# A state-space rotation in two chunks with one phase table, and the end of the mixer in another order

**Trace summary.** How to read it: one execution, slowest core, us unless ns; L and a number is a source line. 1 busy time by engine, 2 the same in 40 slices (tenths; PEclk the granted TensorE clock), 3 DMA queues, 4 the chain that set the end, 5 groups by cost and what they waited for, 6 DMA issues and landing times.

```text
span 1726.5 us, 24076 instructions
## 1 busy us (share of the span) xinstructions
PE 1655.7 (96%) x9104; PEld 1442.2 (84%) x9104; DVE 1356.6 (79%) x1157; ACT 1058.9 (61%) x988; POOL 258.1 (15%) x315
## 2 busy tenths in 40 slices
PE   6989899999999989799999999999999999999997
PEld 6979888999899988588888888888888888888885
DVE  6997466445589756788998987988988988978986
ACT  6545435433546442576776776776776767767775
POOL 2977500000365740000000000000000000000000
PEclk9989999999999999899999999999999999999998
DMA  7433344555444324799999999999999999999992
GB/s 204 156 98 99 106 165 158 189 179 194 155 149 137 98 91 142 268 370 339 363 357 349 359 362 345 350 370 340 349 367 342 356 364 344 356 352 358 352 373 108
DMA packets 236818, 453.77 MB, mean 263 GB/s; under 512 B 12890, under 2 KB 86906, under 8 KB 236746
## 3 DMA queue, kind: packets, MB, share of 16 engines
q1 hardware_dynamic: 235861, 451.51, 73.8%
q0 software_dynamic: 608, 1.21, 0.3%
q10 hardware_dynamic: 277, 0.08, 0.0%
HBM read 451.72 MB, written 1.05 MB: 262 GB/s over the span
## 4 chain that ended last, share of the span: by engine, by line
PE 73%; DVE 14%; POOL 6%; issue 4%; ACT 2%; DMA 1%; SPq 0%; DVEq 0%; ACTq 0%; POOLq 0%
PE bank L1355 22%; PE bank L1357 21%; PE bank L1356 21%; PE bank L1351 6%; DVE conv_acc L1054 3%; DVE raw_lo L889 2%; PE bank L1635 1%; DVE arena L1019 1%; DVE unit_lo L1186 1%; POOL arena L511 1%; ACT unit_hi L801 1%; POOL arena L512 1%; DMA arena<-in_w_in 1%; DVE arena L1008 1%; POOL arena L530 1%
## 5 line engine op out<-in xcount | busy, mean ns | idle before, releaser
L1186 DVE TENSOR_TENSOR unit_lo<-arena,unit_hi 128x2048 fp32r<-128x2048 f32 x336 | 764.2, 2289 | 126.7 <-ACT unit_hi L801 125.7
L801 ACT ACTIVATE unit_hi<-arena 128x2048 fp32r<-128x2048 f32 x336 | 643.9, 1919 | 214.0 <-PE bank L1357 214.0
L1355 PE MATMUL bank<-unit_hi,picked_hi 128*128 128x512 f32 x896 | 354.8, 396 | 1.7 <-DVE unit_lo L1186 1.6
L1357 PE MATMUL bank<-unit_hi,picked_lo 128*128 128x512 f32 x896 | 350.0, 391 | 0.0
L1356 PE MATMUL bank<-unit_lo,picked_hi 128*128 128x512 f32 x896 | 349.3, 390 | 0.0
L1355 PE MATMUL bank<-hT_hi,raw_hi 128*128 128x256 f32 x960 | 280.1, 292 | 18.3 <-DVE raw_lo L889 12.3
L1356 PE MATMUL bank<-hT_lo,raw_hi 128*128 128x256 f32 x960 | 275.4, 287 | 0.0
L1357 PE MATMUL bank<-hT_hi,raw_lo 128*128 128x256 f32 x960 | 275.3, 287 | 0.0
L889 DVE TENSOR_TENSOR raw_lo<-arena,raw_hi 128x2048 fp32r<-128x2048 f32 x83 | 198.1, 2391 | 98.1 <-ACT raw_hi L579 97.3
L1355 PEld LDWEIGHTS bank<-hT_hi,raw_hi 128*128 128x128 f32 x960 | 188.1, 196 | 22.4 <-issue 16.3
L1355 PEld LDWEIGHTS bank<-unit_hi,picked_hi 128*128 128x128 f32 x896 | 168.4, 188 | 38.1 <-DVE unit_lo L1186 4.6
(11 more groups left out here) (318 smaller groups left out, 1893.0 us busy)
## 6 DMA issues: line engine op xcount, KB each, us to landing
arena<-in_moe_w_gate SPq DMA_DIRECT2D x112, 1024.0 KB, 7.0
arena<-in_moe_w_up SPq DMA_DIRECT2D x112, 1024.0 KB, 7.1
arena<-in_moe_w_down SPq DMA_DIRECT2D x112, 1024.0 KB, 6.8
arena<-in_w_in SPq DMA_DIRECT2D x42, 1024.0 KB, 5.0
arena<-in_ffn_w_gate SPq DMA_DIRECT2D x11, 1024.0 KB, 5.2
arena<-in_ffn_w_up SPq DMA_DIRECT2D x11, 1024.0 KB, 5.2
arena<-in_ffn_w_down SPq DMA_DIRECT2D x11, 1024.0 KB, 4.9
arena<-in_w_o SPq DMA_DIRECT2D x8, 1024.0 KB, 4.8
```

The source lines that it names most:

```text
L801: act.activation(unit_hi[:, q], unit_raw[:, r], ACT.Copy).then_inc(g["split_hi"], 1)
L1186: dve.tensor_tensor(unit_lo[:, q], unit_raw[:, r], unit_hi[:, q].bitcast(F32), ALU.subtract).then_inc(g["split_lo"], 1)
L1355: pe.matmul(o, lhs_hi, rhs_hi, start=first, stop=False)
L1357: return pe.matmul(o, lhs_lo, rhs_hi, start=False, stop=last)
```

**Old kernel.**

- time, median of 3 (lowest to highest): 1727.18 us (1724.81 to 1728.6)
- profiled execution: its own time / its span: 1728.31 / 1726.5 us
- busy share TensorE, VectorE, ScalarE, GpSimd: 96%, 79%, 61%, 15%
- mean granted TensorE clock, share of full: 0.984
- one low part of a unit, VectorE (line 889), mean: 2.39 us
- one high part of a unit, ScalarE (line 579), mean: 1.91 us
- chain that ended last: TensorE, VectorE, GpSimd: 73%, 14%, 6%

**Reference program.**

```python
h = rmsnorm(x, g_mix[l])
proj = h @ w_in[l] + b_in[l]
q, k, v, fz, u, cz, gz = jnp.split(proj, SPLITS, axis=-1)
att = fox_attention(q, k, v, log_sigmoid(fz))     # scores + F[t] - F[s], F = cumsum of the log forget gate
ssm = s5_ssm(u, ...)     # x[t] = a_bar * x[t-1] + b_bar @ u[t], complex; y = Re(C x) + D u; gelu; GLU
conv = conformer_conv(cz, ...)     # GLU, causal depthwise conv of 31 taps, LayerNorm, silu
gates = jax.nn.sigmoid(gz).reshape(B, L, N_BRANCH, D)
merged = gates[:, :, 0] * (att @ w_att_out[l]) + gates[:, :, 1] * (ssm @ w_ssm_out[l]) + gates[:, :, 2] * (conv @ w_conv_out[l])
x = x + merged @ w_o[l]
```

**Patch.**

- The phase table holds all eight state tiles over 128 steps, is made once per layer, and serves both chunks of 128 steps. Each scan runs in two chunks; between them the last state of the first chunk is multiplied by the 128-step rotation and carried into the second.
- f_right is made by ScalarE, not by VectorE.
- VectorE does rotation and scan of pair 2 ahead of the second row maxima, and rotation 3 ahead of the second reciprocal. TensorE makes the inputs of pair 3 a gate unit earlier.
- y of the second half is formed ahead of gate unit 10, the GLU product ahead of gate unit 11; ScalarE follows in the same order.

```diff
...
     HJ = NJ // 2
+    HT = T // 2
     PAD = CK - 1
...
         at += 24 * T
-        phase = arena[:, at:at + 2 * HJ * T].rearrange("p (c j t) -> p c j t", c=2, t=T)
+        phase = arena[:, at:at + 2 * NJ * HT].rearrange("p (c j t) -> p c j t", c=2, t=HT)
         at += 2 * HJ * T
...
+        def chunks(a):
+            return a.rearrange("p j (c t) -> p j c t", t=HT)
+
+        def phases(pair):
+            return [phase[:, c, 2 * pair:2 * pair + 2].rearrange("p j (o t) -> p j o t", o=1).to_broadcast([P, 2, 2, HT])
+                    for c in range(2)]
+
         def halves(b):
...
-        PER = dict(pe_f=1, act_qk=12, act_v=2, dve_fz=2, act_f=2, dve_f=9, act_u=2, act_cg=2, dve_cv=2,
-                   pool_mats=8, pe_mats=8, act_mats=8, pool_phase=2, pe_bu=4, dve_bu=4, dve_scan=4, pool_back=4,
+        PER = dict(pe_f=1, act_qk=12, act_v=2, dve_fz=2, act_f=2, dve_f=1, act_right=8, act_u=2, act_cg=2, dve_cv=2,
+                   pool_mats=8, pe_mats=8, act_mats=8, pool_phase=1, pe_bu=4, dve_bu=4, dve_scan=4, pool_back=4,
                    pe_y=2, dve_z=2, act_gelu=1, pe_glu=2, act_glu=1, dve_glu=1, act_gate=24,
...
                 spread_matrices(0)
+                if l:
+                    pool.wait_ge(S_["dve_bu"], l * PER["dve_bu"])
+                cs, sn = phase[:, 0], phase[:, 1]
+                link(pool.memset(cs[:, :, 0:1], 1.0))
+                link(pool.memset(sn[:, :, 0:1], 0.0))
+                w, n = 1, 0
+                while w < HT:
+                    z_re, z_im = (rot_pow[:, c, n, j0:j0 + NJ].rearrange("p (j o) -> p j o", o=1)
+                                  .to_broadcast([P, NJ, w]) for c in range(2))
+                    tmp = [back_flat[:, a * NJ * w:(a + 1) * NJ * w].rearrange("p (j t) -> p j t", t=w)
+                           for a in range(2)]
+                    link(pool.tensor_tensor(tmp[0], cs[:, :, 0:w], z_re, ALU.mult))
+                    link(pool.tensor_tensor(tmp[1], sn[:, :, 0:w], z_im, ALU.mult))
+                    link(pool.tensor_tensor(cs[:, :, w:2 * w], tmp[0], tmp[1], ALU.subtract))
+                    link(pool.tensor_tensor(tmp[0], cs[:, :, 0:w], z_im, ALU.mult))
+                    link(pool.tensor_tensor(tmp[1], sn[:, :, 0:w], z_re, ALU.mult))
+                    last = pool.tensor_tensor(sn[:, :, w:2 * w], tmp[0], tmp[1], ALU.add)
+                    w, n = 2 * w, n + 1
+                    if w < HT:
+                        link(last)
+                    else:
+                        last.then_inc(S_["pool_phase"], 1)
+                        pool.wait_ge(S_["pool_phase"], (l + 1) * PER["pool_phase"])
+                spread_matrices(1)
+
                 for half in range(2):
-
-                    if l and half == 0:
-                        pool.wait_ge(S_["dve_bu"], l * PER["dve_bu"])
-                    if half:
-                        pool.wait_ge(S_["dve_bu"], l * PER["dve_bu"] + 2)
-                        pool.wait_ge(S_["pool_back"], l * PER["pool_back"] + 2)
-                    cs, sn = phase[:, 0], phase[:, 1]
-                    link(pool.memset(cs[:, :, 0:1], 1.0))
-                    link(pool.memset(sn[:, :, 0:1], 0.0))
-                    w, n = 1, 0
-                    while w < T:
-                        zj = j0 + half * HJ
-                        z_re, z_im = (rot_pow[:, c, n, zj:zj + HJ].rearrange("p (j o) -> p j o", o=1)
-                                      .to_broadcast([P, HJ, w]) for c in range(2))
-                        tmp = [back_tmp.rearrange("p c j t -> p (c j t)")[:, a * HJ * w:(a + 1) * HJ * w]
-                               .rearrange("p (j t) -> p j t", t=w) for a in range(2)]
-                        link(pool.tensor_tensor(tmp[0], cs[:, :, 0:w], z_re, ALU.mult))
-                        link(pool.tensor_tensor(tmp[1], sn[:, :, 0:w], z_im, ALU.mult))
-                        link(pool.tensor_tensor(cs[:, :, w:2 * w], tmp[0], tmp[1], ALU.subtract))
-                        link(pool.tensor_tensor(tmp[0], cs[:, :, 0:w], z_im, ALU.mult))
-                        link(pool.tensor_tensor(tmp[1], sn[:, :, 0:w], z_re, ALU.mult))
-                        last = pool.tensor_tensor(sn[:, :, w:2 * w], tmp[0], tmp[1], ALU.add)
-                        w, n = 2 * w, n + 1
-                        if w < T:
-                            link(last)
-                        else:
-                            last.then_inc(S_["pool_phase"], 1)
-                            pool.wait_ge(S_["pool_phase"], l * PER["pool_phase"] + half + 1)
-                    if half == 0:
-                        spread_matrices(1)
-
                     for q in range(2):
...
                         pool.wait_ge(S_["dve_scan"], l * PER["dve_scan"] + pair + 1)
-                        y_re, y_im = (state[:, c, 2 * q:2 * q + 2] for c in range(2))
-                        c_, s_ = (phase[:, c, 2 * q:2 * q + 2] for c in range(2))
-                        ta, tb = back_tmp[:, 0], back_tmp[:, 1]
+                        y_re, y_im = (chunks(state[:, c, 2 * q:2 * q + 2]) for c in range(2))
+                        c_, s_ = phases(pair)
+                        ta, tb = chunks(back_tmp[:, 0]), chunks(back_tmp[:, 1])
                         link(pool.tensor_tensor(ta, y_im, s_, ALU.mult))
...
                     act.activation(dst, bank[n][:, :], ACT.Copy).then_inc(S_["act_mats"], 1)
+
+            def forget_right(l, grp):
+                act.wait_ge(S_["dve_f"], l + 1)
+                if grp:
+                    act.wait_ge(S_["pe_s"], l * PER["pe_s"] + 4)
+                for h in range(4):
+                    hd = 4 * grp + h
+                    act.activation(f_right[0:64, h], f_sum[:], ACT.Identity, scale=f_scale[:, hd:hd + 1],
+                                   bias=f_shift[:, hd:hd + 1]).then_inc(S_["act_right"], 1)
...
                     act.activation(v_sb[:, a], bank[a][:, :], ACT.Copy).then_inc(S_["act_v"], 1)
+                forget_right(l, 0)
                 for b in range(2):
...
                 exps(l, 0)
+                forget_right(l, 1)
                 gate_sigmoids(l, 1, 2)
...
                 gate_sigmoids(l, 6, 7)
+                high_until(m0 + U_G + 9)
                 probs_scaled(l, 1)
...
                 attention_out(l, 1)
-                gate_sigmoids(l, 10, 11)
-
                 act.wait_ge(S_["dve_z"], l * PER["dve_z"] + 2)
                 act.activation(ssm_g[:], ssm_z[:], ACT.Gelu_apprx_tanh).then_inc(S_["act_gelu"], 1)
+                gate_sigmoids(l, 10, 11)
                 act.wait_ge(S_["dve_ln"], l * PER["dve_ln"] + 3)
                 act.activation(ln_r[:], ln_r[:], ACT.Sqrt).then_inc(S_["act_ln"], 1)
-                gate_sigmoids(l, 11, 12)
+                act.wait_ge(S_["pe_glu"], l * PER["pe_glu"] + 2)
+                act.activation(ssm_sig[:], halves(5)[:, :], ACT.Sigmoid).then_inc(S_["act_glu"], 1)
                 act.wait_ge(S_["dve_ln"], l * PER["dve_ln"] + 4)
...
                                    bias=cols[:, l, LB + a:LB + a + 1]).then_inc(S_["act_conv"], 1)
-                act.wait_ge(S_["pe_glu"], l * PER["pe_glu"] + 2)
-                act.activation(ssm_sig[:], halves(5)[:, :], ACT.Sigmoid).then_inc(S_["act_glu"], 1)
+                gate_sigmoids(l, 11, 12)
...
                 half, q = pair // 2, pair % 2
-                dve.wait_ge(S_["pool_phase"], l * PER["pool_phase"] + half + 1)
+                dve.wait_ge(S_["pool_phase"], l * PER["pool_phase"] + 1)
                 dve.wait_ge(S_["pe_bu"], l * PER["pe_bu"] + pair + 1)
...
                     dve.wait_ge(S_["pe_y"], l * PER["pe_y"] + 1)
-                re, im = halves(4)[:, :], halves(5)[:, :]
-                c_, s_ = (phase[:, c, 2 * q:2 * q + 2] for c in range(2))
+                re, im = chunks(halves(4)), chunks(halves(5))
+                c_, s_ = phases(pair)
                 y_re, y_im = (state[:, c, 2 * q:2 * q + 2] for c in range(2))
-                step(dve.tensor_tensor(rot_tmp[:, 0], re, c_, ALU.mult))
-                step(dve.tensor_tensor(rot_tmp[:, 1], im, s_, ALU.mult))
+                step(dve.tensor_tensor(chunks(rot_tmp[:, 0]), re, c_, ALU.mult))
+                step(dve.tensor_tensor(chunks(rot_tmp[:, 1]), im, s_, ALU.mult))
                 step(dve.tensor_tensor(y_re, rot_tmp[:, 0], rot_tmp[:, 1], ALU.add))
-                step(dve.tensor_tensor(rot_tmp[:, 0], im, c_, ALU.mult))
-                step(dve.tensor_tensor(rot_tmp[:, 1], re, s_, ALU.mult))
+                step(dve.tensor_tensor(chunks(rot_tmp[:, 0]), im, c_, ALU.mult))
+                step(dve.tensor_tensor(chunks(rot_tmp[:, 1]), re, s_, ALU.mult))
                 step(dve.tensor_tensor(y_im, rot_tmp[:, 0], rot_tmp[:, 1], ALU.subtract), S_["dve_bu"])
...
                 q = pair % 2
-                for c in range(2):
-                    for a in range(2):
-                        j = l * NJ + 2 * pair + a
-                        y = state[:, c, 2 * q + a]
```

(46 more changed lines are left out.)

**After the run.** The edit hardly moved the run time (+0.21%).

| | before | after |
|---|---|---|
| median (11 runs each) | 1725.85 us | 1730.44 us |
| ratio, 95% interval | | 1.0021, 1.0013 to 1.0030 |
| profiled execution: its own time / span | 1728.31 / 1726.5 us | 1731.28 / 1729.6 us |
| busy VectorE, ScalarE, GpSimd | 1356.6, 1058.9, 258.1 us | 1355.4, 1068.8, 195.2 us |

The kernel became slower by 0.21%. GpSimd lost 63 us of work, VectorE as good as none (1.2 us): it ran 64 more scan pieces and small products and 16 fewer f_right instructions.

A forecast was written before the change was run, and what follows sets the result against it. TensorE's waits in the two mixers were taken as the limit. Per layer -6.8 + 8.5 - 4.1 - 2.9 = -5.3 us, plus little at the first rotation: about -11 us in both, so 1716 us, range 1707 to 1724.

The forecast's parts named there:

- Early part: Mixer up to the first head group's transposes: VectorE sheds f_right, scans cost more, TensorE resumes about 6.8 us earlier per layer.
- Middle: Before the second transposes: scaled probabilities come later, a new TensorE wait of about 6 us plus 2.5 us at lower clock.
- End: At y1: the 4.08 us wait and lower clock go as rotation 3 ends earlier; gates 10, 11 hide gelu, sigmoid.
- the two terms: At the mixer's end, per layer: -4.1 us for the wait and -2.9 us for the lower clock in y1.
- The strongest way to the other side: ScalarE, held at f_right, copies weights late; wait ahead of second transposes over 12 us, about 1733 us; slower: 0.05.

**Why the prediction was wrong.**

Forecast was 1716 us, 11 us faster; it became 4.6 us slower. **The main cause** of the loss is the new end of the mixer. The last states turned back by GpSimd were ready for y of the second half (y1) at 195.3 us of layer 0 before and at 194.7 after, although the second phase table was gone. Before, one gate unit (5.8 us) ran on TensorE while GpSimd turned them; the change puts it behind. From the start of y1 to the output products TensorE took 16.4 us before and 19.4 after: 5.8 us more for the gate unit, 2.8 less because the 16 matmuls of y1 took 3.7 us instead of 6.5 (mean granted clock over them 1.00 of full after; 0.56 before, so mostly the lower of its two levels, 1.2 GHz). Put alone into the kernel before, the new end cost 0.68% (1738.75 us; TensorE waits 10.2 us for y1 instead of 4.1). Put back alone in the changed kernel, it took the loss away (ratio 0.9995 instead of 1.0021).

Added one after the other, the parts give these ratios to the kernel before, timed beside each: one table and chunks alone 1.0066; with f_right by ScalarE 0.9973; with the new end 1.0042; with the new middle, which is the whole change, 1.0021. So the chunked scans with one table are a second cost of nearly the same size, f_right by ScalarE a gain of about 0.9% (measured beside the single table only), and the new middle a gain of about 0.2% with the new end, where the two intervals just touch. With the old end the same middle costs about 0.2% (0.9973 to 0.9995): the parts are not additive.

In the forecast's own sum another term missed by most. The forecast was 10.6 us less over both layers, the profiled span 3.1 us more; of these 13.7 us the early part is 9.5, the end 4.9, what lies behind the mixers 0.8, and the middle took 1.5 back.

Point by point:

- *Early part, up to the first transposes: with f_right off VectorE, TensorE resumes 6.8 us earlier per layer.* This step failed, and it is the largest miss. The second scores start 1.2 us earlier in layer 0, and the early part of layer 1 gains 2.9 us. (Kernels with the same early part, with middle or end put back, started the second scores of layer 0 at 146.5 to 146.8 us, the changed one at 147.15: such a difference holds to about 0.6 us.) First, 12.3 us of waits for low parts were read as one wait of 5.5 us in each layer, but in layer 1 the wait at that place was 2.1 us, and another of 2.2 us stood ahead of the first scores (timeline of TensorE before):

```profile
500.25 0.39 PE L1355 MATMUL bank<-hT_hi,raw_hi 128*128 128x256 f32 x1 [2.17 <-DVE raw_lo L889]
...
558.52 0.36 PE L1355 MATMUL bank<-hT_hi,raw_hi 128*128 128x256 f32 x1 [2.10 <-DVE raw_lo L889]
```

  Second, a scan in chunks costs 1.8 us more a pair, not 1. Third, f_right was priced at 4.4 us for both sets; the first took 1.73 us in layer 0 (4.95 in layer 1), and in layer 0 VectorE lost more than that beside GpSimd's table: eight convolution taps took 8.29 us instead of 6.61, and rotation 0 began 1.0 us later (93.42 against 92.42). Fourth, new waits were not counted: the second f_right set (2.09 us) and the later exponentials stand on ScalarE ahead of gate 1's sigmoids, for which TensorE waits 3.2 us in layer 0 and 1.2 in layer 1, and y of the first half waits 1.5 us for GpSimd in layer 1. With this set moved behind the sigmoids the wait of 3.2 us fell to 1.3 us and one of 2.1 us for VectorE took its place.
- *Middle: a new wait of about 6 us and 2.5 us at the lower clock, 8.5 us in all.* This held: waits of 1.78 and 4.07 us, and the second transposes 7.8 us later relative to the scores. It had been placed right too: exponentials behind scan 2, reciprocal behind gate unit 9's low part and rotation 3.
- *End: the wait of 4.08 us and the lower clock in y1 go, because rotation 3 ends earlier.* This step failed where it matters: the states were not ready earlier. Rotation 3 did end 2.2 us earlier (177.72 us against 179.90), although VectorE was idle for 7.4 us ahead of gate unit 9's low part, whose high part now stands on ScalarE behind the late exponentials. But the reciprocal now stands ahead of scan 3, and the scan in chunks took 4.65 us instead of 2.87, so scan 3 ended at 182.65 us instead of 182.81. Timelines of VectorE, before and then after:

```profile
178.31 1.59 DVE L1011 TENSOR_TENSOR arena<-arena 128x512 f32<-128x512 f32 x1
179.94 2.87 DVE L1019 TENSOR_TENSOR_SCAN arena<-sm,arena 128x256 f32<-128x256 f32 x4
```

```profile
177.03 0.69 DVE L1024 TENSOR_TENSOR arena<-arena 128x512 f32<-128x512 f32 x1
177.76 0.20 DVE L1060 RECIPROCAL att_rs<-att_sum 128x8 f32<-128x8 f32 x1
```

  The wait at y1 shrank to 1.7 us because TensorE, held up in the middle, came to it later (at 193.0 us instead of 191.3, although one gate unit less stands ahead of it), and a wait that shrinks for that reason is no gain. From the transposes on the end gave 4.3 us in layer 0 and 4.8 in layer 1, where the two terms were 7.0. The gelu and the sigmoid were hidden, as foreseen, but the kernel before had no wait for them that could go.
- *The strongest way to the other side* was a second wait of over 12 us through late weight copies. The time did end on that side, but not so: that wait was 4.07 us.

The sum by layer 0's landmarks is -1.2 + 7.8 - 4.3 = +2.3 us where -6.8 + 8.5 - 7.0 = -5.3 was forecast. With the new end, time won ahead of y1 is not worth its length, though: with the middle put back TensorE started the second transposes 8.3 us earlier and then waited 11.0 us for y1 instead of 1.7.

Why the states did not come earlier even with the old middle: with one table, chunks and f_right by ScalarE, rotation 2 began 4.0 us earlier than before (2.5 us of it the wait for the second table that was gone), and the stretch from there to the end of scan 3 grew from 21.5 to 24.7 us. The scans alone took 1.8 us more at pair 2 and 2.8 us more at pair 3 (5.6 us against 2.87), of which a shorter idle time ahead of the low part (0.88 us for 1.92) gave 1.0 back. What the missing second table gives is thus eaten by the scans it demands. How much of the table's whole cost lies in the scans and how much in its denser run beside the convolution was not separated.

**What to carry to other kernels.**

Removing work from an engine moves the end only if what waited on it starts earlier: follow the chain to the last consumer and check that its ready time moves before reordering that consumer. A filler that runs while a late operand is made is free; put behind it, it can cost its whole length: with the old middle a unit of 5.8 us so moved cost 5.9 us in layer 0 and 10.4 us in both layers. Read each wait where it stands in each layer, not the total divided by the layers, and when work moves to another engine, look which small product stands behind it in the new queue.

**What the runs showed of the hardware.**

VectorE's slowdown beside GpSimd depended on where the operands lay. Timeline of VectorE of the kernel after, rotation 1 beside the first back-rotation, and GpSimd in the same stretch:

```profile
111.63 0.69 DVE L1020 TENSOR_TENSOR arena<-bank,arena 128x512 f32<-128x512 f32 x1
112.35 1.70 DVE L1021 TENSOR_TENSOR arena<-arena 128x512 f32<-128x512 f32 x1
114.08 0.69 DVE L1022 TENSOR_TENSOR arena<-bank,arena 128x512 f32<-128x512 f32 x1
```

```profile
108.72 3.43 POOL L535 TENSOR_TENSOR arena<-arena 128x512 f32<-128x512 f32 x1
112.22 1.27 POOL L536 TENSOR_TENSOR arena<-arena 128x512 f32<-128x512 f32 x1
```

Products with one operand in a PSUM bank kept 0.69 us; the one with both in SBUF took 1.70. GpSimd's own took from 1.3 to 1.6 us or 3.2 to 3.4. Eight convolution taps, both tensors in SBUF, took 3.26 us free, 8.29 to 10.03 beside the eight-tile table and 6.61 beside the four-tile one; f_right on VectorE took 1.73 us free and 4.39 beside GpSimd.

The Trainium skill, page "SBUF — State Buffer", section "Who interferes with whom", states that a VectorE instruction with two SBUF inputs contends with a GpSimd instruction that reads SBUF, that one with at most one SBUF input outside the two-port modes does not, and that tensor_scalar can enter such a mode when its operands allow it. The 0.69, 1.70 and 4.39 us agree with it.

Four scans of 128 steps took 1.80 us and four of 256 steps 2.87: half the length costs 63% of the time. A second such set, which starts from the carried state, took 2.04 us, and with four small operations of 0.16 us between the two a pair took 4.7 us.
